# Three weight buffers and two result bank sets in the late first-layer tiles, shorter merges, and more gate writes in the routing phase

## The chip, the cores and the metric

The program runs on one core of one Trainium2 chip. The time is device microseconds of one execution, the median of several runs. The engines are PE (TensorE: matmuls; PEld: its weight loads), DVE (VectorE), ACT (ScalarE), POOL (GpSimd) and SP (SyncE, which issues most of the loads and stores). Each engine takes its instructions in the order of its program, and waits on semaphores that other engines or landed transfers raise. The core has 16 DMA engines that all queues share.

## What is computed

One step of a one-layer encoder for 1024 prompt tokens and 32 running tokens. The part that matters here is the last one, the PEER channel mixer: 16384 experts of one neuron each, of which each token uses 8 heads times 16.

```python
def peer_rows(xr, wq, k1, k2, u_tab, v_tab):
    q = (xr @ wq).astype(f32).reshape(L, PEER_HEADS, D_KEY)
    s1 = jnp.einsum('lhk,hnk->lhn', q[..., :HALF_KEY], k1.astype(f32))
    s2 = jnp.einsum('lhk,hnk->lhn', q[..., HALF_KEY:], k2.astype(f32))
    v1, i1 = lax.top_k(s1, PEER_TOPK)
    v2, i2 = lax.top_k(s2, PEER_TOPK)
    cand = (v1[..., :, None] + v2[..., None, :]).reshape(L, PEER_HEADS, PEER_TOPK * PEER_TOPK)
    best, flat = lax.top_k(cand, PEER_TOPK)
    ...
    expert = row * N_KEYS + col
    gate = jax.nn.softmax(best, axis=-1)
    act = jax.nn.gelu(jnp.einsum('lhkd,ld->lhk', jnp.take(u_tab, expert, axis=0), xr))
    coef = (gate * act).astype(xr.dtype)
    return jnp.einsum('lhk,lhkd->ld', coef, jnp.take(v_tab, expert, axis=0))
```

`peer_rows` is called for 128 tokens at a time. Everything before it (norm, projection, SSD scan, attention, output projection) and the final norm are not touched by the change.

## The kernel before

The 1056 tokens are nine tiles of 128 (the last has 32). The first six tiles (768 tokens) take a **dense** way: gelu(x U) is computed for all 16384 experts, 128 experts at a time (128 *first-layer tiles*), and stored in `scratch_hidden`; the gates go into a zeroed table `scratch_gates` in memory, at [expert, token]; at the end `coef = hidden * gate` is multiplied with V, 128 experts a step. The last three tiles take a **sparse** way: for each of 288 units POOL gathers 128 rows of 8 KB (`sparse_rows`, a *gather*, `Sparse.gather`), DVE takes a dot product (L1653, `dot`), ACT a gelu and a scale, and DVE adds the row times that coefficient (L1676, `add`). Six row buffers (`BUFS`) turn over: gather n waits until unit n-6 has been added (`consumed`).

Three phases matter, each closed by a barrier of all engines (a phase ends when the last engine is done and its transfers have landed).

- **Routing** (`routing_phase`). PE computes first-layer tiles 2 to 81 from weights that were split into a high and a low part earlier (`ReadyHidden`): 2 x 24 matmuls of 128x384 a tile. ACT takes the gelu of each half (L1481), and SP stores it. DVE meanwhile runs `tile(i)` for the nine token tiles (top 16 of 256 sums, indices, softmax); the exponential in the middle of it is ACT's, put after first-layer tile `EXP_AT[i]` of ACT's own program. After `tile(i)` for i = 1 to 6 comes `merge(i - 1)`: 128 instructions (L1816), one a slot, each of which compares one slot's expert with all 128 slots of the token and adds up the gates where they are equal, so that a token that picks an expert in two heads has both gates in one number. POOL then writes gates: a *gate write* (`Scatter.issue`, L1595) puts one slot of 128 tokens into `scratch_gates`. There are 6 x 128 = 768. Those of one head of one token tile (16) are a unit; a unit waits until its token tile is merged and until the unit of the head before it, of the same token tile, has landed. The order of the units is fixed, and POOL doesn't wait for PE between them: the loop over j in POOL's program only cuts the list, and how many it writes in this phase is `ROUTE_SCATTERS`.
- **Hidden** (`hidden_phase`). PE computes first-layer tiles 82 to 127 (46 tiles, class `Hidden`) from raw weights: SP loads 512 KB (`raw`), ACT makes the high part (`split_high`, L1475), DVE the low part (`split_low`, L1485). There are two buffers of each, and one set of result banks. DVE's program is, for each tile: the low part of the next tile, the adds of the tile before, this tile's dots. POOL's is, for each tile: its gathers (104 over 44 tiles, after 6 ahead), then its share of the gate writes (`HIDDEN_SCATTERS` is the total by the end of the phase).
- **Value** (`value_phase`). Two passes of 128 steps, for three token tiles each. A step loads 512 KB of V, 192 KB of gates and 192 KB of hidden values (SP, four buffers), and does 18 matmuls of 128x512. DVE's program has in each step, beside the splits and the product with the gates, the adds and dots of the sparse units. POOL does 80 gathers over pass 1 and the rest over pass 2; the remaining gate writes are spread over the first 122 steps. Ahead of pass 2, SP waits until all gates of its three token tiles have landed, and everything that SP would load after that stands behind this wait.

## Time and profile before

| | us |
|---|---|
| median of 3 runs (lowest, highest) | 3616.11 (3609.99, 3622.79) |
| the profiled execution | 3617.78 |
| its span, first to last instruction | 3616.0 |

| stretch of the profiled execution | us from the start |
|---|---|
| routing: first matmul to last | 1230.9 to 1907.7 |
| POOL's gate writes in it | 1341.8 to 1855.2 |
| hidden: POOL's first gather to its last gate write | 1915.7 to 2385.7 |
| hidden: first matmul to last | 1921.0 to 2372.1 |
| value: POOL's first write, first matmul | 2396.2, 2411.0 |
| last matmul of pass 1, first of pass 2 | 2960.5, 2981.9 |
| end | 3616.0 |

The profile is of one execution, and times count from its first instruction. A line tells an engine, the line of the kernel, the tiles written and read, the count, the busy time and the mean of one, and how long the engine sat idle before these instructions and what ended that. An engine that is idle costs nothing unless the end of the phase waits for it.

### The profile page before, as it was taken

How to read it: one execution, taken by the hardware profiler on the slowest of the kernel's cores; microseconds unless marked ns; L12 is line 12 of the kernel's file. 1: busy time of each engine (PE TensorE's matmuls, PEld its weight loads, DVE VectorE, ACT ScalarE, POOL GpSimd, SP SyncE). 2: the span in 40 equal slices, each digit the busy share in tenths (PEclk: the TensorE clock that was granted, in tenths of full speed). 3: DMA queues.
4: the chain of work that ended last, by engine and by line, in shares of the span. 5: the costliest groups of instructions: out<-in, count | busy, mean ns of one | idle time of the engine just before them, and what ended most of it. 6: DMA issues, size and time to landing. Idle time of an engine off the chain costs nothing. (4 is left out here: it accounts for less than half of the span.)

```text
span 3616.0 us, 47705 instructions
## 1 busy us (share of the span) xinstructions
PE 3232.4 (89%) x16719; PEld 2814.9 (78%) x16719; DVE 2486.7 (69%) x5833; ACT 1074.8 (30%) x2014; POOL 1816.8 (50%) x1506
## 2 busy tenths in 40 slices
PE   4999778989899899999998898859999979979998
PEld 3999654445699899999998888848877757767666
DVE  4921845554288897777765667648878859978995
ACT  2322223444222111111112222224433325333343
POOL 4882067600230017777734788858888863323320
PEclk9999868999999999999999999979999989999999
DMA  4794159703394255555557899979999989999995
GB/s 171 286 354 176 66 200 318 264 1 105 127 405 172 81 171 168 175 176 168 172 178 286 328 350 354 338 281 368 353 350 357 353 306 367 403 382 403 400 372 173
DMA packets 291078, 945.32 MB, mean 261 GB/s; under 512 B 55456, under 2 KB 156960, under 8 KB 232000
## 3 DMA queue, kind: packets, MB, share of 16 engines
q1 hardware_dynamic: 186240, 457.68, 35.9%
q0 software_dynamic: 102912, 478.63, 35.4%
q10 hardware_dynamic: 1728, 6.49, 0.4%
q8 instruction: 110, 1.80, 0.2%
q14 instruction: 88, 0.72, 0.1%
HBM read 742.76 MB, written 199.45 MB: 261 GB/s over the span
## 5 line engine op out<-in xcount | busy, mean ns | idle before, releaser
L1595 POOL DMA_INDIRECT scratch_gates<-routes_merged,routes_at x768 | 942.2, 1227 | 594.0 <-DVE mixed L1816 321.0
L2044 PE MATMUL val_acc<-n_hi 128*128 128x512 f32 x1536 | 614.8, 400 | 139.1 <-DVE n_lo L2079 135.4
L2045 PE MATMUL val_acc<-n_lo,n_hi 128*128 128x512 f32 x1536 | 606.2, 395 | 0.0
L2046 PE MATMUL val_acc<-n_hi,n_lo 128*128 128x512 f32 x1536 | 605.8, 394 | 0.0
L1642 POOL DMA_INDIRECT sparse_rows<-in_uv_rows,routes_at x256 | 373.0, 1457 | 448.4 <-DVE mixed L1676 335.7
L1653 DVE CUSTOM_DVE_ANT_0 sparse_rows<-sparse_rows,mixed 128x1024 f32<-128x1024 f32 x288 | 350.6, 1221 | 206.1 <-DMA sparse_rows<-in_uv_rows,routes_at 186.2
L2044 PEld LDWEIGHTS val_acc<-n_hi 128*128 128x128 f32 x1536 | 293.0, 191 | 235.2 <-DVE n_lo L2068 154.3
L122 PE MATMUL route_hidden<-n_hi,route_u_both 128*128 128x384 f32 x1280 | 432.5, 338 | 12.0 <-DMA route_u_both<-scratch_u_split 12.0
L123 PE MATMUL route_hidden<-n_lo,route_u_both 128*128 128x384 f32 x1280 | 434.1, 339 | 0.0
L124 PE MATMUL route_hidden<-n_hi,route_u_both 128*128 128x384 f32 x1280 | 432.7, 338 | 0.0
L1676 DVE SCALAR_TENSOR_TENSOR mixed<-sparse_rows,sparse_coef,mixed 128x1024 f32<-128x1024 f32 x288 | 363.8, 1280 | 10.6 <-ACT sparse_coef L1667 10.5
L2046 PEld LDWEIGHTS val_acc<-n_hi,n_lo 128*128 128x128 f32 x1536 | 293.2, 191 | 63.4
L2045 PEld LDWEIGHTS val_acc<-n_lo,n_hi 128*128 128x128 f32 x1536 | 293.6, 191 | 58.8
L2068 DVE TENSOR_TENSOR n_lo<-val_v_raw,n_hi 128x1024 fp32r<-128x1024 f32 x256 | 312.2, 1219 | 37.1 <-ACT n_hi L2016 37.1
L2016 ACT ACTIVATE n_hi<-val_v_raw 128x1024 fp32r<-128x1024 f32 x256 | 268.6, 1049 | 196.6 <-PE val_acc L2046 132.0
L122 PE MATMUL hid_hidden<-n_hi,hid_u_hi 128*128 128x384 f32 x736 | 259.2, 352 | 55.1 <-DVE hid_u_lo L1485 55.1
L123 PE MATMUL hid_hidden<-n_lo,hid_u_hi 128*128 128x384 f32 x736 | 254.9, 346 | 0.0
L124 PE MATMUL hid_hidden<-n_hi,hid_u_lo 128*128 128x384 f32 x736 | 254.4, 346 | 0.0
L122 PEld LDWEIGHTS route_hidden<-n_hi,route_u_both 128*128 128x128 f32 x1280 | 241.1, 188 | 12.3 <-DMA route_u_both<-scratch_u_split 12.3
L1481 ACT ACTIVATE route_hidden_out<-route_hidden 128x384 f32<-128x384 f32 x160 | 78.7, 492 | 565.2 <-PE route_hidden L124 565.1
L124 PEld LDWEIGHTS route_hidden<-n_hi,route_u_both 128*128 128x128 f32 x1280 | 241.2, 188 | 0.0
L123 PEld LDWEIGHTS route_hidden<-n_lo,route_u_both 128*128 128x128 f32 x1280 | 241.1, 188 | 0.0
(296 smaller groups left out, 6074.8 us busy)
## 6 DMA issues: line engine op xcount, KB each, us to landing
val_v_raw<-in_v_rows SPq DMA_DIRECT2D x256, 512.0 KB, 6.9
route_u_both<-scratch_u_split SPq DMA_DIRECT2D x80, 1024.0 KB, 5.7
scratch_gates<-mixed POOLq DMA_DIRECT2D x96, 512.0 KB, 51.8
val_gate<-scratch_gates SPq DMA_DIRECT2D x256, 192.0 KB, 7.9
val_coef<-scratch_hidden SPq DMA_DIRECT2D x256, 192.0 KB, 7.8
scratch_u_split<-inproj_u_both POOLq DMA_DIRECT2D x40, 1024.0 KB, 5.1
scratch_u_split<-sb_u_both POOLq DMA_DIRECT2D x40, 1024.0 KB, 5.2
scratch_hidden<-route_hidden_out SPq DMA_DIRECT2D x160, 192.0 KB
```

The source lines that it names most:

```text
L122: nc.tensor.matmul(out, w_hi[:, k, :], x_hi[:, k, tok], start=(k == 0), stop=False)
L123: nc.tensor.matmul(out, w_hi[:, k, :], x_lo[:, k, tok], start=False, stop=False)
L124: last = nc.tensor.matmul(out, w_lo[:, k, :], x_hi[:, k, tok], start=False, stop=(k == DC - 1))
L1595: pool.indirect_dma_start(self.t["gates"].rearrange("c r (l o) -> (c r l) o", o=1), bass.IndirectOffsetOnAxis(ap=self.routes.at[:, i, slot ...
L1642: pool.indirect_dma_start(self.rows[:, n % BUFS], None, self.t["uv_rows"], bass.IndirectOffsetOnAxis(ap=self.index(u, s), axis=0)).then_in ...
L1653: self.nc.vector.tensor_tensor_reduce(row, row, self.x[u], 1.0, 0.0, ALU.mult, ALU.add, self.hidden[:, u, s:s + 1]).then_inc(self.dotted, 1)
L1676: self.nc.vector.scalar_tensor_tensor(self.y[u], self.rows[:, n % BUFS, D:], self.coef[:, u, s:s + 1], self.y[u], ALU.mult, ALU.add).then_ ...
L2016: nc.scalar.activation(v_hi[:, s], v_raw[:, s], ACT.Copy).then_inc(v_split, 1)
L2044: nc.tensor.matmul(out, c_hi[:, s, tok], v_hi[:, s, to], start=(j == 0), stop=False)
L2045: nc.tensor.matmul(out, c_hi[:, s, tok], v_lo[:, s, to], start=False, stop=False)
L2046: last = nc.tensor.matmul(out, c_lo[:, s, tok], v_hi[:, s, to], start=False, stop=(j == KEYS - 1))
L2068: nc.vector.tensor_tensor(v_lo[:, s], v_raw[:, s], v_hi[:, s].bitcast(F32), ALU.subtract).then_inc(v_ready, 1)
```

## The change

Four edits. (1) In the hidden phase three buffers of raw, high and low weights in place of two (`U_DEEP`): three loads and three high parts stand ahead of the loop, each later one is issued three tiles ahead, and DVE makes the low part two tiles ahead. (2) In the routing and the hidden phase two sets of result banks, so that PE may start a tile while the gelu of the tile before is still to come. (3) A merge is a copy of the first head's 16 gates and 112 instructions: a slot of head h sums over the first 16 (h + 1) slots alone. The units of one token tile are written in the order of the heads, so the last one written holds the whole sum. (4) `EXP_AT` is earlier, 440 gate writes stand in the routing phase in place of 350, and 560 are done by the end of the hidden phase in place of 500: 120 in the hidden phase in place of 150, and 208 in the value phase in place of 268.

```diff
--- before.py
+++ after.py
@@ -72,12 +72,14 @@
 LATE = KEYS - EARLY
 BUFS = 6
 VB = 4
+U_DEEP = 3
 ZERO_COLS = 1024
 ZERO_DMAS = KEYS * P * DENSE // (P * ZERO_COLS)
 SAME_ROWS = 8
-EXP_AT = (3, 7, 18, 29, 40, 51, 62, 73, 77)
-SCATTER_FROM, ROUTE_SCATTERS = 17, 350
-HIDDEN_SCATTERS = 500
+MERGES = 1 + HK - TOPK
+EXP_AT = (2, 5, 13, 20, 28, 36, 44, 52, 56)
+SCATTER_FROM, ROUTE_SCATTERS = 12, 440
+HIDDEN_SCATTERS = 560
 HIDDEN_UNITS, FIRST_PASS_UNITS = 104, 80
 FIRST_SPLITS = 40
 
@@ -1445,20 +1447,28 @@
 class Hidden:
 
 
-    def __init__(self, nc, t, sb, ps, sem, x_hi, x_lo, base, tiles, acc=None):
-        self.nc, self.t, self.x_hi, self.x_lo, self.base, self.tiles = nc, t, x_hi, x_lo, base, tiles
-        self.raw = sb("u_raw", [P, 2, DC, P])
-        self.hi, self.lo = sb("u_hi", [P, 2, DC, P], F32R), sb("u_lo", [P, 2, DC, P], F32R)
+    def __init__(self, nc, t, sb, ps, sem, x_hi, x_lo, base, tiles, acc=None, deep=2):
+        self.nc, self.t, self.x_hi, self.x_lo, self.base, self.tiles, self.deep = nc, t, x_hi, x_lo, base, tiles, deep
+        self.raw = sb("u_raw", [P, deep, DC, P])
+        self.hi, self.lo = sb("u_hi", [P, deep, DC, P], F32R), sb("u_lo", [P, deep, DC, P], F32R)
+        self.banks = 2 if acc is None else 1
+        self.acc = ps("hidden", [P, 2, ND, 512]) if acc is None else acc[:].unsqueeze(1)
+        self.landed = [sem(f"u_landed{u}") for u in range(deep)]
+        self.split, self.ready = sem("u_split"), sem("u_ready")
+        self.outputs(sb, sem)
+
...
+    def bank(self, j, n):
+        return self.acc[:, j % self.banks, n, :NBD]
+
     def load(self, sp, j):
-        if j >= 2:
-            sp.wait_ge(self.ready, j - 1)
-        sp.dma_start(self.raw[:, j % 2], self.t["peer_u"][j + self.base]).then_inc(self.landed[j % 2], 16)
+        if j >= self.deep:
+            sp.wait_ge(self.ready, j - self.deep + 1)
+        sp.dma_start(self.raw[:, j % self.deep], self.t["peer_u"][j + self.base]).then_inc(self.landed[j % self.deep], 16)
 
     def store(self, sp, j, n):
         sp.wait_ge(self.activated, ND * j + n + 1)
@@ -1469,28 +1479,32 @@
             sp.wait_ge(self.stored[u], 16 * ND * ((tiles + 1 - u) // 2))
 
     def split_high(self, act, j):
-        act.wait_ge(self.landed[j % 2], 16 * (j // 2) + 16)
-        if j >= 2:
-            act.wait_ge(self.products, ND * (j - 1))
-        self.nc.scalar.activation(self.hi[:, j % 2], self.raw[:, j % 2], ACT.Copy).then_inc(self.split, 1)
+        at = j % self.deep
+        act.wait_ge(self.landed[at], 16 * (j // self.deep) + 16)
+        if j >= self.deep:
+            act.wait_ge(self.products, ND * (j - self.deep + 1))
+        self.nc.scalar.activation(self.hi[:, at], self.raw[:, at], ACT.Copy).then_inc(self.split, 1)
 
...
+    def products_of(self, pe, j, n, hi, lo):
+        if j >= self.banks:
+            pe.wait_ge(self.activated, ND * (j - self.banks) + n + 1)
+        project(self.nc, self.bank(j, n), hi, lo, self.x_hi, self.x_lo, n, NBD).then_inc(self.products, 1)
 
     def multiply(self, pe, j, n):
         if n == 0:
             pe.wait_ge(self.ready, j + 1)
-        if j >= 1:
-            pe.wait_ge(self.activated, ND * (j - 1) + n + 1)
-        project(self.nc, self.acc[:, n, :NBD], self.hi[:, j % 2], self.lo[:, j % 2], self.x_hi, self.x_lo, n, NBD).then_inc(self.products, 1)
+        self.products_of(pe, j, n, self.hi[:, j % self.deep], self.lo[:, j % self.deep])
 
 
...
@@ -1589,7 +1598,7 @@
         for i, h, k in self.units[self.done:self.done + count]:
             slot = h * TOPK + k
             if k == 0:
-                pool.wait_ge(self.routes.merged_ready, HK * (i + 1))
+                pool.wait_ge(self.routes.merged_ready, MERGES * (i + 1))
                 if h:
                     pool.wait_ge(self.routes.scattered[i], 16 * TOPK * h)
             pool.indirect_dma_start(self.t["gates"].rearrange("c r (l o) -> (c r l) o", o=1),
@@ -1809,12 +1818,14 @@
 
                 def merge(i):
 
-                    for slot in range(HK):
-                        row = same[:, slot % SAME_ROWS]
-                        if i or slot >= SAME_ROWS:
-                            dve.wait_ge(routes.merged_ready, HK * i + slot - SAME_ROWS + 1)
-                        nc.vector.scalar_tensor_tensor(row, expert[:, i], expert[:, i, slot:slot + 1], routes.gate[:, i],
-                                                       ALU.is_equal, ALU.mult,
+                    nc.vector.tensor_copy(routes.merged[:, i, :TOPK], routes.gate[:, i, :TOPK]).then_inc(routes.merged_ready, 1)
+                    for slot in range(TOPK, HK):
+                        n = MERGES * i + slot - TOPK + 1
+                        upto = slice(0, slot // TOPK * TOPK + TOPK)
+                        if n > SAME_ROWS:
+                            dve.wait_ge(routes.merged_ready, n - SAME_ROWS + 1)
+                        nc.vector.scalar_tensor_tensor(same[:, n % SAME_ROWS, upto], expert[:, i, upto], expert[:, i, slot:slot + 1],
+                                                       routes.gate[:, i, upto], ALU.is_equal, ALU.mult,
                                                        accum_out=routes.merged[:, i, slot:slot + 1]).then_inc(routes.merged_ready, 1)
 
                 dve.wait_ge(ids_landed, 16)
@@ -1828,19 +1839,19 @@
 
 
     with phase(nc, "hid") as (sb, ps, sem, blk):
-        make = Hidden(nc, t, sb, ps, sem, x_hi, x_lo, EARLY, LATE)
+        make = Hidden(nc, t, sb, ps, sem, x_hi, x_lo, EARLY, LATE, deep=U_DEEP)
         scatters = spread_evenly(HIDDEN_SCATTERS - scatter.done, LATE)
         cleared = sem("cleared")
         with blk as block:
             @block.sync
             def _(sp):
-                make.load(sp, 0)
-                make.load(sp, 1)
+                for j in range(U_DEEP):
+                    make.load(sp, j)
                 for a in range(1, GROUPS):
                     sp.dma_start(sparse.x[2][SAMPLE * a:SAMPLE * a + SAMPLE], sparse.x[2][:SAMPLE]).then_inc(sparse.packed, 16)
                 for j in range(LATE):
-                    if j + 2 < LATE:
-                        make.load(sp, j + 2)
+                    if j + U_DEEP < LATE:
+                        make.load(sp, j + U_DEEP)
                     for n in range(ND):
                         make.store(sp, j, n)
                 make.sync_end(sp, LATE)
@@ -1864,9 +1875,10 @@
                 nc.vector.memset(sparse.y[2][2 * SAMPLE:], 0.0).then_inc(cleared, 1)
                 dve.wait_ge(cleared, 2)
                 make.split_low(nc.vector, dve, 0)
+                make.split_low(nc.vector, dve, 1)
                 for j in range(LATE):
-                    if j + 1 < LATE:
-                        make.split_low(nc.vector, dve, j + 1)
+                    if j + 2 < LATE:
+                        make.split_low(nc.vector, dve, j + 2)
                     if j >= 1:
                         sparse.add(dve, uses[j - 1])
                     sparse.dot(dve, uses[j])
@@ -1874,15 +1886,15 @@
             @block.scalar
             def _(act):
                 act.preload_act_table_set("gelu_and_others")
-                make.split_high(act, 0)
-                make.split_high(act, 1)
+                for j in range(U_DEEP):
+                    make.split_high(act, j)
                 for j in range(LATE):
                     make.activate(act, j, 0)
                     if j >= 1:
                         sparse.activate(act, uses[j - 1])
                     make.activate(act, j, 1)
-                    if j + 2 < LATE:
-                        make.split_high(act, j + 2)
+                    if j + U_DEEP < LATE:
+                        make.split_high(act, j + U_DEEP)
 
 
 def value_phase(nc, t, sparse, scatter, routes, mixed, n_hi, n_lo):
```

On POOL, the end of the routing phase and the start of the hidden phase (L1595: gate writes; L1642: gathers). Before:

```order
L1595 DMA scratch_gates<-routes_merged,routes_at 12582912x1 x350
L1707 UNCONDITIONAL_BRANCH
L108 ISA
L1854 UNCONDITIONAL_BRANCH
L1642 DMA sparse_rows<-in_uv_rows,routes_at 128x2048 x8
L1595 DMA scratch_gates<-routes_merged,routes_at 12582912x1 x3
L1642 DMA sparse_rows<-in_uv_rows,routes_packed_at 128x2048
```

and after (L1604: gate writes; L1651: gathers):

```order
L1604 DMA scratch_gates<-routes_merged,routes_at 12582912x1 x440
L1716 UNCONDITIONAL_BRANCH
L110 ISA
L1865 UNCONDITIONAL_BRANCH
L1651 DMA sparse_rows<-in_uv_rows,routes_at 128x2048 x8
L1604 DMA scratch_gates<-routes_merged,routes_at 12582912x1 x2
L1651 DMA sparse_rows<-in_uv_rows,routes_packed_at 128x2048
```

90 gate writes moved ahead of the phase's end; between the gathers of the hidden phase stand two or three where three or four stood.

On DVE, the merge that follows a token tile in the routing phase (L1816 before). Before:

```order
L1803 SCALAR_TENSOR_TENSOR routes_at<-route_expert,routes_token_ids 128x128
L1806 TENSOR_TENSOR routes_gate<-route_shifted,route_total 128x128
L1816 SCALAR_TENSOR_TENSOR mixed,routes_merged<-route_expert,routes_gate 128x128 x128
L1763 TENSOR_TENSOR route_wide_buf<-top_v 128x2048
L1767 MAX route_best_v<-route_wide_buf 128x8 x8
```

and after:

```order
L1815 TENSOR_TENSOR routes_gate<-route_shifted,route_total 128x128
L1821 COPY routes_merged<-routes_gate 128x16
L1827 SCALAR_TENSOR_TENSOR mixed,routes_merged<-route_expert,routes_gate 128x32 x16
L1827 SCALAR_TENSOR_TENSOR mixed,routes_merged<-route_expert,routes_gate 128x48 x16
L1827 SCALAR_TENSOR_TENSOR mixed,routes_merged<-route_expert,routes_gate 128x64 x16
L1827 SCALAR_TENSOR_TENSOR mixed,routes_merged<-route_expert,routes_gate 128x80 x16
L1827 SCALAR_TENSOR_TENSOR mixed,routes_merged<-route_expert,routes_gate 128x96 x16
L1827 SCALAR_TENSOR_TENSOR mixed,routes_merged<-route_expert,routes_gate 128x112 x16
L1827 SCALAR_TENSOR_TENSOR mixed,routes_merged<-route_expert,routes_gate 128x128 x16
L1772 TENSOR_TENSOR route_wide_buf<-top_v 128x2048
```

128 instructions 128 wide became a copy and 112 of 32 to 128, 80 wide in the mean.

On DVE, the start of the hidden phase (`hid_u_lo` is the low part of the weights, the ISA rows are the dots and the read of their sums). Before:

```order
L1485 TENSOR_TENSOR hid_u_lo<-hid_u_raw,hid_u_hi 128x1024 x2
L1653 ISA sparse_rows,sparse_hidden<-sparse_rows,mixed 128x1024
L1653 ISA sparse_hidden 128x1
L1653 ISA sparse_rows,sparse_hidden<-sparse_rows,mixed 128x1024
L1653 ISA sparse_hidden 128x1
L1485 TENSOR_TENSOR hid_u_lo<-hid_u_raw,hid_u_hi 128x1024
```

and after:

```order
L1497 TENSOR_TENSOR hid_u_lo<-hid_u_raw,hid_u_hi 128x1024 x3
L1662 ISA sparse_rows,sparse_hidden<-sparse_rows,mixed 128x1024
L1662 ISA sparse_hidden 128x1
L1662 ISA sparse_rows,sparse_hidden<-sparse_rows,mixed 128x1024
L1662 ISA sparse_hidden 128x1
L1497 TENSOR_TENSOR hid_u_lo<-hid_u_raw,hid_u_hi 128x1024
```

The low part that stands ahead of a tile's dots is now that of the tile after the next.

## Rows read from the trace of the kernel before

**Rows 1.** Page, 40 equal slices of the span: busy tenths of POOL and of DMA.
```profile
POOL 4882067600230017777734788858888863323320
DMA  4794159703394255555557899979999989999995
```

**Rows 2.** Page, the chain that ended last: share of the span by engine and line.
```profile
POOL scratch_gates L1595 9%; DMA val_coef<-scratch_hidden 5%; POOL sparse_rows L1642 3%; DVE n_lo L2068 2%; DVE mixed L1676 2%; DVE sparse_rows L1653 1%; PE val_acc L2044 1%; PE val_acc L2045 1%; PE val_acc L2046 1%; DVE val_coef L2074 1%; DVE n_lo L2079 1%; DMA out_y<-val_y 1%; SPq L1995 0%; DVE val_y L1966 0%; SPq L1992 0%
```

**Rows 3.** Stretches: length, PE, PEld, DVE, ACT, POOL busy (count), PE clock, DMA share, GB/s.
```profile
1341.78:1855.20 513.42, 513.42 (x2927) 513.42 (x2926) 369.62 (x1748) 74.43 (x137) 384.88 (x350) 1.00 0.57 173
1915.65:2360.80 445.15, 400.58 (x2160) 395.46 (x2160) 297.67 (x354) 121.12 (x340) 344.19 (x242) 0.95 0.92 341
2360.80:2396.15 35.35, 8.71 (x49) 8.38 (x48) 6.07 (x6) 2.12 (x7) 19.61 (x19) 0.72 0.51 183
2411.00:2961.00 550.00, 532.29 (x2286) 435.91 (x2286) 449.73 (x614) 215.60 (x409) 438.71 (x336) 0.98 0.97 351
2961.00:2982.00 21.00, 0.11 (x1) 0.14 (x1) 2.41 (x4) 1.58 (x2) 8.11 (x9) 0.56 0.75 286
2982.00:3520.00 538.00, 476.44 (x1966) 369.49 (x1967) 483.12 (x659) 216.13 (x444) 164.44 (x100) 0.97 0.99 389
```

**Rows 4.** POOL in time, routing phase: start, length, instruction, [idle before it <- releaser].
```profile
1341.78 2.26 POOL L1595 DMA_INDIRECT scratch_gates<-routes_merged,routes_at  x1 [315.17 <-DVE mixed L1816]
...
1522.87 1.06 POOL L1595 DMA_INDIRECT scratch_gates<-routes_merged,routes_at  x1 [0.31 <-issue]
...
1525.61 2.73 POOL L1595 DMA_INDIRECT scratch_gates<-routes_merged,routes_at  x1 [0.30 <-issue]
...
1837.64 0.97 POOL L1595 DMA_INDIRECT scratch_gates<-routes_merged,routes_at  x1 [5.34 <-DMA scratch_gates<-routes_merged,routes_at]
...
1915.65 0.99 POOL L1642 DMA_INDIRECT sparse_rows<-in_uv_rows,routes_at  x1 [60.47 <-DMA routes_packed_at<-routes_at]
```

**Rows 5.** DVE in time, routing phase: end of token tile 0, end of the first merge.
```profile
1269.48 0.29 DVE L1796 TENSOR_REDUCE route_total<-route_shifted 128x8 f32<-128x128 f32 x1 [8.90 <-ACT route_shifted L1734]
...
1340.84 2.28 DVE L1763 TENSOR_TENSOR route_wide_buf<-top_v 128x2048 f32<-128x2048 f32 x1
```

**Rows 6.** Groups by line: name, count | busy us, mean ns | idle before, releasers.
```profile
L1816 DVE SCALAR_TENSOR_TENSOR mixed<-route_expert,routes_gate 128x128 f32<-128x128 f32 x768 | 210.4, 347 | 0.9 <-DVE routes_gate L1806 0.8
L1676 DVE SCALAR_TENSOR_TENSOR mixed<-sparse_rows,sparse_coef,mixed 128x1024 f32<-128x1024 f32 x288 | 363.8, 1280 | 10.6 <-ACT sparse_coef L1667 10.5
```

**Rows 7.** The routing phase's matmuls of one line: ns least/median/most, first and last start.
```profile
L124 PE MATMUL route_hidden<-n_hi,route_u_both x1280: 331/338/522, 1231.7 to 1907.3; 128*128 128x384 f32 x183
```

**Rows 8.** Groups of POOL in the hidden phase, as Rows 6.
```profile
L1595 POOL DMA_INDIRECT scratch_gates<-routes_merged,routes_at x150 | 208.0, 1386 | 58.3 <-issue 45.1 <-DMA scratch_gates<-routes_merged,routes_at 13.2
L1642 POOL DMA_INDIRECT sparse_rows<-in_uv_rows,routes_at x98 | 138.8, 1417 | 104.8 <-DMA routes_packed_at<-routes_at 60.5 <-issue 27.4 <-DVE mixed L1676 16.9
```

**Rows 9.** Hidden phase: PE's first matmul line, and the low part's waiters.
```profile
L122 PE MATMUL hid_hidden<-n_hi,hid_u_hi 128*128 128x384 f32 x736 | 259.2, 352 | 55.1 <-DVE hid_u_lo L1485 55.1
```

**Rows 10.** Last dot of the hidden phase on DVE; POOL's last gather and writes there.
```profile
2360.84 1.29 DVE L1653 CUSTOM_DVE_ANT_0 sparse_rows<-sparse_rows,mixed 128x1024 f32<-128x1024 f32 x1 [3.71 <-DMA sparse_rows<-in_uv_rows,routes_at]
...
2371.90 0.95 POOL L1642 DMA_INDIRECT sparse_rows<-in_uv_rows,routes_at  x1 [0.30 <-issue]
...
2384.69 0.97 POOL L1595 DMA_INDIRECT scratch_gates<-routes_merged,routes_at  x1 [0.30 <-issue]
2396.15 0.97 POOL L1595 DMA_INDIRECT scratch_gates<-routes_merged,routes_at  x1 [10.49 <-POOLq L108]
```

**Rows 11.** Groups of POOL in the value phase's first pass, as Rows 6.
```profile
L1595 POOL DMA_INDIRECT scratch_gates<-routes_merged,routes_at x268 | 349.4, 1304 | 92.0 <-issue 81.5 <-POOLq L108 10.5
```

**Rows 12.** Between the passes: SP's issues, then PE, in time.
```profile
2939.81 0.60 SPq L1998 DMA_DIRECT2D val_coef<-scratch_hidden  x1
2970.37 0.33 SPq L1992 DMA_DIRECT2D val_v_raw<-in_v_rows  x1
```

**Rows 13.** Between the passes: PE's first matmul of pass 2.
```profile
2981.89 0.77 PE L2044 MATMUL val_acc<-n_hi 128*128 128x512 f32 x1 [21.02 <-DVE n_lo L2079]
```

More of the change, by code:

```diff
@@ L1517, in multiply @@
             pe.wait_ge(self.landed[j % 2], 16 * (j // 2) + 16)
[L1518 to L1520 removed]
+        self.products_of(pe, j, n, self.both[:, j % 2, 0], self.both[:, j % 2, 1])
 class Presplit:
```

23 lines of the change are left out of this document (8 added, 15 removed).

## The prediction

> **What bounds the kernel now.** I read the slices of the page first. POOL stands at 7 to 8 tenths from slice 14 to slice 32 with one dip, and DMA at 9 from slice 21 on [rows 1]. Then the chain that ended last: its largest part is POOL's gate writes, 9% of the span, where PE's matmuls have 1% each [rows 2]. So I asked, stretch by stretch, whether POOL, DMA or PE sets the end.
>
> *Routing.* PE is busy for the whole of 513.42 us while POOL writes 350 gates [rows 3]. A tile costs PE (1907.3 - 1231.7) / 80 = 8.45 us [rows 7]. POOL starts at 1341.78, when the first merge is done, ends at 1915.65 - 60.47 = 1855.2, and then waits for the end of the phase [rows 4]. PE sets the end; POOL has some 50 us to spare before PE's last matmul.
>
> *Hidden.* From the first gather to the last dot 445.15 us pass, in which PE needs 46 tiles x 8.45 = 389; it waits 55.1 us for low parts [rows 3, 9]. Those stand in DVE's program behind dots, and dots wait for gathers: the last one came 3.71 us late [rows 10]. POOL's gathers have 0.30 us ahead of them almost always, which is its issue time, not a wait [rows 8]. So POOL is full: 110 gathers x (1.417 + 0.30) = 189 and 150 writes x (1.386 + 0.30) = 253, with 15 for the first turn of the buffers and 13.2 of waits for landed units [rows 8] make 470, against 2385.66 - 1915.65 = 470.0 measured [rows 4, 10]. DMA is close behind: 0.92 x 445.15 = 410 us of work [rows 3].
>
> *Value, pass 1.* 550 us for 128 steps, 4.30 a step. DMA is at 0.97 and POOL is full too [rows 3]; its part is worked out below. At the end SP waits from 2940.4 to 2970.4 for the last gates [rows 12], and PE stands still for 21.02 us [rows 13].
>
> *Value, pass 2.* No gate writes are left; DMA is at 0.99 with 389 GB/s [rows 3]. The change doesn't touch it.
>
> **The change, part by part.** The sum is made against the profiled execution, 3617.78 us, 1.7 above the median.
>
> *Narrower merges, earlier exponentials: POOL starts 18 us earlier.* An instruction of a merge costs 210.4 / 768 = 0.274 us at 128 columns, so a merge 35.1 [rows 6]. From 128 to 1024 columns this kind of instruction goes from 347 to 1280 ns, 1.04 ns a column [rows 6]; 80 columns in the mean give 0.274 - 48 x 0.00104 = 0.224, and 112 of them 25.1; the copy of 16 columns adds 0.1. In place of 35.1 that is 25.2 (bounds: 30.7 if width costs nothing, 21.9 if it goes with the width). DVE had waited 8.90 us for the first exponential until 1269.48, and reached the end of the first merge 71.36 us later [rows 5]. The exponential now comes one tile (8.45) earlier, within that wait; the next one two tiles earlier, ahead of DVE's need. So the first merge ends at 1340.84 - 8.45 - 9.9 = 1322.5 and POOL starts at 1323.6. Tile and merge together now take about 60 us, and `EXP_AT` asks for one in 7 or 8 tiles (59 or 68 us), so ACT doesn't stand before an unready exponential, and PE doesn't behind ACT. Were it otherwise, the second bank set would cover one tile.
>
> *90 more writes in the routing phase: +54 us.* The 350 writes took 513.4 us. An undisturbed one is 0.97 + 0.30 = 1.27 [rows 4], 444.5 in all; the other 69 are waits for landed units (like the 5.34 at 1837.64) and writes that took up to 2.73 while DVE ran the wide instructions of a token tile [rows 4]. After, POOL meets one more token tile (+6), two more units of one and the same token tile in a row (+10), shorter merges (-3): 82. 440 x 1.27 + 82 = 641, and POOL ends at 1323.6 + 641 = 1964.6, 57 us after PE's last matmul. The hidden phase begins when its last write has landed and the barrier is through: I take the 5.3 of a unit's wait, between 1.4 and the 10.5 that followed the hidden phase's last write [rows 4, 10]. First gather at 1970 in place of 1915.65: **+54** (42 to 62). PE idles; nothing hides it, because the hidden phase waits for POOL.
>
> *30 fewer writes in the hidden phase, three buffers: -33 us.* POOL's part to the last dot falls by 28 of the 30 writes, 28 x 1.686 = 47, and by the two unit waits (12.6), to 385. DMA's work doesn't fall, but for some 4 us of the writes: 406. DMA becomes the bound. At 0.985 in place of 0.92 that is 412 or so: 445 - 414 = 31 saved. The tail behind the last dot (35.35, in it ten writes, now eight) gives 2.5. The floor is POOL's: 60 + 2.5 saved; the least is 15, if 0.92 is all that DMA gives. The third buffer and the second low part ahead take PE's 55 us of waits apart from DVE's stalls, but PE then has 23 us of slack behind DMA and ends where the gathers let it: 0 by itself. So has the second bank set: in routing PE has no idle time to give [rows 3]. The third load stands ahead of three short copies on SP and the third low part ahead of the first dot on DVE; both pass within the burst of the first six gathers. What hides them is DMA, and if gathers were not late, they would be worth up to the 55.
>
> *60 fewer writes in pass 1: -23 us.* POOL had 438.71 + 336 x 0.30 = 540 us of work in those 550 [rows 3], loses 60 x (1.304 + 0.30) = 96 [rows 11], and is no longer full; its last write comes some nine steps before the end, so SP doesn't wait, and PE's 21.02 goes but for 4 (the adds between the passes stay): -17. The 550 us are at 0.97 of DMA already; they can give 0.015 x 550 = 8, of which I take 6. Bounds -8 and -34 (the second at pass 2's rate).
>
> *Sum.* 3617.8 + 54 - 33 - 23 = 3615.8: **3616 us**. The added writes are paid where POOL comes to hold up PE, and are earned back only as far as DMA, close behind POOL, lets them.
>
> *A rule against the trace.* A write at the end of a merge (1522.87) took 1.06 us where others took 0.97 [rows 4]; the first write took 2.26, beside a token tile's first instruction of 128x2048 on DVE (1340.84 to 1343.12) [rows 4, 5]. The 2.26 fits that; the 1.06 doesn't, since merges have two inputs too and follow each other without a gap. By the rule five shorter merges would give POOL 5 x 10 = 50 us, and the sum would be 3566, as in B; by the rows they give 3, which is in the sum.
>
> **The rivals.**
>
> *A. DMA speeds up once POOL lets it: 3580.* With no gate writes about, pass 2 moves 389 GB/s at 0.99, where hidden and pass 1 have 341 / 0.92 = 371 and 351 / 0.97 = 362 [rows 3]. If the writes are what slows the others and fewer of them free DMA, hidden comes to 445 - 55 and 2.5 less in the tail, and pass 1 gives 34: 3617.8 + 54 - 57.5 - 34 = 3580. For it: the three rates fall in the order of the writes per us. Against: only a fifth of them goes.
>
> *B. POOL's writes in routing run free of DVE: 3566.* The last exponential stands after tile 56, at 1231.7 + 57 x 8.45 = 1713, in place of tile 77, at 1891 [rows 7], so DVE is done that much earlier, and merges are shorter. If of the 69 us only the landed-unit waits stay (eight of at most 5.3 each, some 32 in all), POOL ends at 1323.6 + 559 + 32 = 1915, and the phase grows by 4 instead of 54: 3617.8 + 4 - 33 - 23 = 3566. Against: the seven token tiles are all still there, and each has its wide instructions.
>
> *C. Slower: DMA at 0.92 is already full in hidden: 3640.* Transfers of 8 KB, 4 KB and 1.5 KB rows mixed with stores may have no better share. Then POOL's freed time turns into waits of gathers for `consumed`, and hidden gives only the unit waits (12.6) and the tail (2.5), pass 1 only the stall (17): 3617.8 + 54 - 15 - 17 = 3640. It decides if hidden's DMA share stays at or under 0.94. For it: hidden's 341 GB/s is the lowest rate of the three long stretches; against: pass 1, with the same two queues, has 0.97 [rows 3].
>
> *D. The merges don't get shorter.* With 0.274 at any width a merge is 30.7, POOL starts 5.5 later: 3621. The change then doesn't do there what it says, and little follows.
>
> **How the numbers follow.** A measurement of this kernel can tell some 0.3%, 10.8 us, from no change: 3605 to 3627 is "within". The forecast has 0.40, and D 0.05, both within; A 0.25 and B 0.10 are faster; C 0.20 is slower. So faster 0.35, same 0.45, slower 0.20. The three terms' own bounds put the forecast between 3590 and 3640. The range reaches down to A, and up over C: 3579 to 3642; it leaves out B and the ends of A and C, under 2 in 10.
>
> **What would show it.** In the routing phase: merges of about 25 us, POOL's first write near 1324, 440 writes with spacings of 1.27 to 1.46, its last near 1964, and PE idle from 1908 to some 1975. In hidden: 435 to 460 us from first gather to the barrier in place of 2396.15 - 1915.65 = 480.5, DMA at 0.97 or more up to the last dot, gathers of POOL that wait for the adds now and then, no waits of PE for low parts early, some late. In pass 1: no gap of 21 us at the end, SP not held. I would be wrong with POOL ending at 1920 or at 1990 in routing, a hidden phase of 470 or of 420, or PE's 21 us still there. If ACT waits for DVE before an exponential, the routing phase grows by something that I have not priced.

## The result, and the profile after

The changed kernel takes 3558.86 us (four runs, 3550.71 to 3566.19) against 3616.82 (3609.99 to 3622.79) for the kernel before in the same comparison: a ratio of 0.9842 (95% interval 0.9821 to 0.9862). The forecast was 3616, its range ended at 3579. The profiled execution took 3562.68 us, 3560.9 of them span. Stretch by stretch, both from their profiled executions:

| stretch | before | after | difference | forecast |
|---|---|---|---|---|
| start to routing's first matmul | 1230.9 | 1240.2 | +9.3 | 0 |
| to POOL's first gather (routing) | 684.8 | 729.9 | +45.2 | +54 |
| to POOL's first gate write of the value phase (hidden) | 480.5 | 425.2 | -55.3 | -33 |
| to the first value matmul | 14.9 | 14.2 | -0.6 | 0 |
| to PE's last step of pass 1 (127 steps, and the stall ahead of the 128th) | 570.9 | 520.2 | -50.6 | -23 |
| to the end | 634.1 | 631.1 | -3.0 | 0 |
| span | 3616.0 | 3560.9 | -55.1 | -2 |

The first row is no effect of the change: nothing ahead of routing was edited, and the kernel with the new counts alone (e2 below), which is the kernel before up to there, starts routing at 1240.4; the other runs start it between 1234.3 and 1241.4.

One label in the table of the kernel before needs setting right: the matmul at 2981.89 is not the first of pass 2 but the first of the 128th and last step of pass 1 (2286 matmuls, 127 steps of 18, stand ahead of it). DVE's program takes each step's product with the gates ahead of the split that the step before needs, so SP's wait for the last gates holds PE one step early.

The chain of waits of the changed kernel (shares of the span, by engine, then by line; the line numbers have moved: gate writes L1604, gathers L1651, merges L1827):

```profile
PE 18%; DVE 7%; DMA 5%; issue 1%; SPq 1%; DVEq 0%; ACT 0%
PE val_acc L2056 6%; PE val_acc L2058 6%; PE val_acc L2057 6%; DMA val_coef<-scratch_hidden 5%; DVE n_lo L2080 2%; DVE mixed L1685 2%; DVE sparse_rows L1662 1%; DVE n_lo L2091 1%; DVE val_coef L2086 1%; DMA out_y<-val_y 0%; SPq L2007 0%; DVE val_y L1978 0%; SPq L2004 0%; DVE val_y L1968 0%; SPq L1991 0%
```

In [rows 2] POOL's gate writes led with 9%, and each matmul line had 1%. Now the gate writes are gone from the list and the three matmul lines of the value phase have 6% each: pass 1 is PE's. Both lists reach back only to the start of the value phase, so they say nothing of routing and hidden.

The same three long stretches as in [rows 3], in the same columns (hidden, pass 1, pass 2):

```profile
1970.10:2378.05 407.95, 390.85 (x2208) 389.61 (x2208) 303.67 (x360) 123.16 (x347) 323.89 (x221) 0.98 1.00 380
2409.50:2929.00 519.50, 519.47 (x2283) 430.25 (x2284) 456.62 (x621) 220.42 (x415) 383.55 (x285) 1.00 1.02 384
2929.00:3467.00 538.00, 480.35 (x1980) 375.37 (x1979) 482.11 (x657) 215.75 (x442) 164.15 (x100) 0.97 1.00 388
```

PE is busy for 519.47 of 519.50 us in pass 1, and DMA moves 384 GB/s where it moved 351; in hidden 380 where it moved 341. The share that stood at 0.92 and 0.97 is now 1.00 and 1.02. The lull in which SP waits is not what makes the difference: up to 2930, ahead of it, pass 1 before had 0.98 and 356, and up to 2910 it now has 1.02 and 387. Pass 2 is what it was.

POOL in time, at routing's end and at hidden's end:

```profile
1332.36 2.26 POOL L1604 DMA_INDIRECT scratch_gates<-routes_merged,routes_at  x1 [297.28 <-DVE mixed L1827]
...
1963.02 0.97 POOL L1604 DMA_INDIRECT scratch_gates<-routes_merged,routes_at  x1 [0.30 <-issue]
1970.13 0.99 POOL L1651 DMA_INDIRECT sparse_rows<-in_uv_rows,routes_at  x1 [6.14 <-POOLq L110]
...
2388.28 0.97 POOL L1604 DMA_INDIRECT scratch_gates<-routes_merged,routes_at  x1 [0.30 <-issue]
2395.29 0.97 POOL L1604 DMA_INDIRECT scratch_gates<-routes_merged,routes_at  x1 [6.05 <-POOLq L110]
```

PE across the end of routing:

```profile
1915.52 0.34 PE L126 MATMUL route_hidden<-n_hi,route_u_both 128*128 128x384 f32 x1
1975.44 0.69 PE L124 MATMUL hid_hidden<-n_hi,hid_u_hi 128*128 128x384 f32 x1 [59.58 <-DVE hid_u_lo L1497]
```

POOL starts 1332.36 - 1240.18 = 92.2 us after the phase's first matmul, in place of 110.9 [rows 4]; its last write starts 47.5 us after PE's last matmul there, and PE idles for 59.58. The forecast had 57 for the first and 67 for the second (1908 to 1975). That its last write (1964) and PE's restart (1975) come out to the microsecond is luck: the phase began 9.3 us later than before, and its growth was forecast 9 too large.

The merges, by form (the columns of [rows 6]; widest and narrowest):

```profile
L1827 DVE SCALAR_TENSOR_TENSOR mixed<-route_expert,routes_gate 128x128 f32<-128x128 f32 x96 | 26.6, 341 | 0.0
...
L1827 DVE SCALAR_TENSOR_TENSOR mixed<-route_expert,routes_gate 128x32 f32<-128x32 f32 x96 | 17.4, 246 | 0.0
```

That is (341 - 246) / 96 = 0.99 ns a column, where 1.04 was taken.

POOL's groups in hidden (1970 to 2396), then in pass 1, in the columns of [rows 6]:

```profile
L1604 POOL DMA_INDIRECT scratch_gates<-routes_merged,routes_at x121 | 172.1, 1422 | 42.6 <-issue 36.6 <-POOLq L110 6.0
L1651 POOL DMA_INDIRECT sparse_rows<-in_uv_rows,routes_at x98 | 142.0, 1449 | 51.3 <-issue 26.2 <-DVE mixed L1685 19.0 <-POOLq L110 6.1
```
```profile
L1604 POOL DMA_INDIRECT scratch_gates<-routes_merged,routes_at x207 | 280.4, 1354 | 63.2 <-issue 63.2
L1651 POOL DMA_INDIRECT sparse_rows<-in_uv_rows,routes_at x70 | 92.4, 1321 | 72.8 <-DVE mixed L1685 59.9 <-issue 12.8
```

In hidden POOL is as full as before [rows 8]: apart from the changes of phase (POOLq) and 19.0 us for the adds (16.9 before), its idle time is issue. The 13.2 us of waits for landed units are gone, and each instruction takes 32 to 36 ns more. In pass 1 it now waits 59.9 us for the adds (L1685) to free row buffers: it has room there, where before it had 21.6 us of such waits.

### The profile page after: what moved, and what is told of

It is laid out like the page before. It is cut to its first block and busy times, and to the rows that moved or that the text cites. A ratio compares the mean times of both kernels' runs of the same rounds, so it can differ in the third digit from the quotient of the medians.

```text
span 3560.9 us, 47516 instructions
## 1 busy us (share of the span) xinstructions
PE 3205.9 (90%) x16719; PEld 2802.8 (79%) x16719; DVE 2421.5 (68%) x5647; ACT 1075.7 (30%) x2014; POOL 1803.7 (51%) x1506
## 5 line engine op out<-in xcount | busy, mean ns | idle before, releaser
L1604 POOL DMA_INDIRECT scratch_gates<-routes_merged,routes_at x768 | 920.3, 1198 | 566.9 <-DVE mixed L1827 302.9
L2056 PE MATMUL val_acc<-n_hi 128*128 128x512 f32 x1536 | 611.7, 398 | 98.6 <-DVE n_lo L2091 95.6
L1651 POOL DMA_INDIRECT sparse_rows<-in_uv_rows,routes_at x256 | 379.1, 1481 | 423.2 <-DVE mixed L1685 371.0
L1662 DVE CUSTOM_DVE_ANT_0 sparse_rows<-sparse_rows,mixed 128x1024 f32<-128x1024 f32 x288 | 349.7, 1218 | 79.8 <-DMA sparse_rows<-in_uv_rows,routes_at 72.6
L1685 DVE SCALAR_TENSOR_TENSOR mixed<-sparse_rows,sparse_coef,mixed 128x1024 f32<-128x1024 f32 x288 | 363.8, 1280 | 5.7 <-ACT sparse_coef L1676 5.6
L124 PE MATMUL hid_hidden<-n_hi,hid_u_hi 128*128 128x384 f32 x736 | 251.1, 341 | 61.8 <-DVE hid_u_lo L1497 61.8
```

What stands on the lines that cost most here:

```text
L124: nc.tensor.matmul(out, w_hi[:, k, :], x_hi[:, k, tok], start=(k == 0), stop=False)
L1604: pool.indirect_dma_start(self.t["gates"].rearrange("c r (l o) -> (c r l) o", o=1), bass.IndirectOffsetOnAxis(ap=self.routes.at[:, i, slot ...
L1651: pool.indirect_dma_start(self.rows[:, n % BUFS], None, self.t["uv_rows"], bass.IndirectOffsetOnAxis(ap=self.index(u, s), axis=0)).then_in ...
L1662: self.nc.vector.tensor_tensor_reduce(row, row, self.x[u], 1.0, 0.0, ALU.mult, ALU.add, self.hidden[:, u, s:s + 1]).then_inc(self.dotted, 1)
L1685: self.nc.vector.scalar_tensor_tensor(self.y[u], self.rows[:, n % BUFS, D:], self.coef[:, u, s:s + 1], self.y[u], ALU.mult, ALU.add).then_ ...
L2056: nc.tensor.matmul(out, c_hi[:, s, tok], v_hi[:, s, to], start=(j == 0), stop=False)
```

## The experiments

Two theories were to be told apart. **Issue**: hidden and pass 1 were bound by the time that POOL spends on issuing gate writes and gathers, and DMA's high share was no limit. **Load**: the gate writes burden DMA, so that fewer of them make it faster (the forecast's rival A). Beside them stood the buffers, which the forecast had put at zero. The ratio is to the runs of the kernel before that were taken together with each kernel. The columns below: hidden from POOL's first gather to the first value matmul; pass 1, with its stall, from DVE's first low split of the coefficients to the 129th (L2091, L2079 before).

| kernel | median us | ratio to before, 95% | hidden | pass 1 |
|---|---|---|---|---|
| before | 3616.82 | | 495.4 | 574.1 |
| after | 3558.86 | 0.9842 (0.9821 to 0.9862) | 439.4 | 520.3 |
| e1, old counts | 3613.11 | 0.9998 (0.9977 to 1.002) | 489.3 | 571.4 |
| e2, counts only | 3586.83 | 0.9922 (0.9892 to 0.9952) | 437.2 | 520.5 |
| e4, POOL busy | 3612.77 | 0.9998 (0.9979 to 1.0016) | 439.7 | 574.4 |
| e5, DMA busy | 3554.17 | 0.9832 (0.9794 to 0.9871) | 436.6 | 518.4 |
| i1, merge early | 3512.45 | 0.9714 (0.9698 to 0.9731) | 430.4 | 519.6 |
| i2, i1 with 460 | 3517.58 | 0.9716 (0.9699 to 0.9733) | 423.1 | 520.1 |
| i3, i2, two buffers | 3522.18 | 0.9739 (0.9723 to 0.9756) | 425.3 | 521.0 |
| i4, 446 and 540 | 3505.67 | 0.9706 (0.9670 to 0.9743) | 422.6 | 528.6 |
| i5, 446 and 520 | 3520.36 | 0.9751 (0.9713 to 0.9789) | 420.6 | 547.8 |

### Which part of the change is it?

The changed kernel with the old counts:

```diff
-SCATTER_FROM, ROUTE_SCATTERS = 12, 440
-HIDDEN_SCATTERS = 560
+SCATTER_FROM, ROUTE_SCATTERS = 12, 350
+HIDDEN_SCATTERS = 500
```

> The changed kernel with the old counts of gate writes (350 by the end of the routing phase, 500 by the end of the hidden phase); narrower merges, earlier exponentials, three weight buffers and two bank sets stay. POOL's time as the bound: hidden again has 150 writes on POOL and stays at 470 to 480 us from the first gather to the first write of the value phase, pass 1 at some 571 with its stall, the routing phase ends with PE as before: 3610 to 3620 us. Buffers as the source of hidden's gain: hidden at some 430, so 3570 to 3580, though the number of writes is the old one.

The kernel before with the new counts:

```diff
-SCATTER_FROM, ROUTE_SCATTERS = 17, 350
-HIDDEN_SCATTERS = 500
+SCATTER_FROM, ROUTE_SCATTERS = 17, 440
+HIDDEN_SCATTERS = 560
```

> The kernel before with the new counts alone (440 and 560): wide merges, late exponentials, two buffers, one bank set. POOL's time as the bound: the routing phase grows by some 64 us (POOL starts 18 us later than in the changed kernel), hidden gives some 45 to 55 and pass 1 some 50, so 3570 to 3585. Buffers as the source of hidden's gain: hidden stays at 465 to 480, so 3610 to 3620.

With the old counts nothing is left of the gain: 0.9998. Hidden and pass 1 of that kernel (the columns of [rows 3]) read like those of before, with three buffers and two bank sets in place:

```profile
1921.10:2366.00 444.90, 403.37 (x2208) 397.52 (x2208) 303.94 (x360) 122.49 (x347) 342.55 (x245) 0.96 0.94 346
2410.40:2956.00 545.60, 527.79 (x2286) 432.03 (x2286) 450.66 (x614) 215.16 (x409) 434.42 (x335) 0.99 0.97 353
```

With the new counts and nothing else, two buffers and one bank set included, hidden and pass 1 read like those of after:

```profile
1997.30:2415.00 417.70, 393.58 (x2208) 391.01 (x2208) 303.43 (x360) 123.09 (x347) 326.85 (x230) 0.98 0.99 379
2434.50:2954.00 519.50, 519.50 (x2285) 430.01 (x2286) 456.56 (x621) 220.63 (x415) 382.68 (x285) 1.00 1.01 384
```

So the counts make the gains, and the buffers make none that shows (e1's interval leaves them 8 us either way; its hidden stretch is 6 us shorter than before). The 3587 us lie just above what was expected: routing took 72 us more than before, not 64. What the other parts are worth shows in POOL's times in routing of this kernel:

```profile
1350.24 2.26 POOL L1595 DMA_INDIRECT scratch_gates<-routes_merged,routes_at  x1 [314.76 <-DVE mixed L1816]
...
1990.18 0.97 POOL L1595 DMA_INDIRECT scratch_gates<-routes_merged,routes_at  x1 [0.30 <-issue]
1997.29 0.99 POOL L1642 DMA_INDIRECT sparse_rows<-in_uv_rows,routes_at  x1 [6.15 <-POOLq L108]
```

The first gather comes 27 us later than in the changed kernel (1970.13; both phases began within 0.3 us of each other): 18 of them because POOL starts at 1350.24 in place of 1332.36, the other 9 while it writes. This is the gain of the merges and exponentials, and it counts only because 440 writes make POOL the end of the phase; with 350 it is hidden.

### POOL's time, or the load on DMA?

The first kernel takes POOL's time without a transfer, the second makes the transfers without POOL's time. Both start from the changed kernel.

```diff
...
                         scatter.issue(pool, scatters[g])
+                        if g < KEYS - 6 and g % 2 == 0:
+                            for n in range(2 * g, 2 * g + 4):
+                                if n >= 2:
+                                    pool.wait_ge(idled, n - 1)
+                                nc.gpsimd.memset(idle_row[:1, n % 2], 0.0).then_inc(idled, 1)
...
```

> The changed kernel with 61 groups of four memsets (one partition, 440 columns) put into POOL's program among the gate writes of the value phase's pass 1: some 2 us of POOL per group, as much as the 60 gate writes that the change took out of that pass, and no transfer. POOL's time as the bound: pass 1 goes from 520 back to 560 to 580 and the stall at its end returns, so 3600 to 3625 us. The writes' load on DMA as the bound: no change, 3555 to 3566.

```diff
...
                         sp.dma_start(coef[:, s], t["hidden"][j, :, tok]).then_inc(h_landed[s], 16)
+                        if g < KEYS - 6 and g % 2 == 0:
+                            sp.dma_start(t["spare"][:, j:j + 1], routes.gate[:, 0, :1], allow_slow_non_contiguous=True).then_inc(spare_landed, 16)
...
```

> The changed kernel with 61 more writes in pass 1, each of 128 single elements of 4 bytes, 512 bytes apart in memory, issued by SP's queue instead of POOL: the transfer without POOL's time. The writes' load on DMA as the bound: pass 1 goes back towards 570, so 3595 to 3615 us. POOL's time as the bound: 3555 to 3570.

Pass 1 with the memsets, as a stretch, and POOL's groups in it:

```profile
2410.50:2958.80 548.30, 529.57 (x2286) 433.69 (x2286) 450.23 (x614) 215.95 (x409) 462.27 (x514) 0.98 0.96 351
```
```profile
L1604 POOL DMA_INDIRECT scratch_gates<-routes_merged,routes_at x204 | 268.3, 1315 | 60.3 <-issue 60.3
L2080 POOL MEMSET val_idle_row<- 1x440 f32 x236 | 98.6, 456 | 0.0
L1651 POOL DMA_INDIRECT sparse_rows<-in_uv_rows,routes_at x67 | 87.7, 1309 | 36.3 <-DVE mixed L1685 21.6 <-issue 14.7
```

And PE ahead of its last step of pass 1, in time:

```profile
2958.38 0.39 PE L2060 MATMUL val_acc<-n_hi,n_lo 128*128 128x512 f32 x1
2981.66 0.76 PE L2058 MATMUL val_acc<-n_hi 128*128 128x512 f32 x1 [22.89 <-DVE n_lo L2098]
```

How POOL's time reaches PE shows on DVE, whose dots stand in its program between the splits that PE needs. The dots of pass 1 and what they waited for, in the kernel before, in the changed one and with the memsets:

```profile
L1653 DVE CUSTOM_DVE_ANT_0 sparse_rows<-sparse_rows,mixed 128x1024 f32<-128x1024 f32 x79 | 96.5, 1221 | 77.5 <-DMA sparse_rows<-in_uv_rows,routes_at 71.5 <-DMA sparse_rows<-in_uv_rows,routes_packed_at 6.0
L1662 DVE CUSTOM_DVE_ANT_0 sparse_rows<-sparse_rows,mixed 128x1024 f32<-128x1024 f32 x80 | 97.4, 1217 | 0.0
L1662 DVE CUSTOM_DVE_ANT_0 sparse_rows<-sparse_rows,mixed 128x1024 f32<-128x1024 f32 x79 | 96.3, 1219 | 75.3 <-DMA sparse_rows<-in_uv_rows,routes_at 65.9 <-DMA sparse_rows<-in_uv_rows,routes_packed_at 9.4
```

Where POOL is full its gathers come late, the dots wait for them, and the splits behind the dots come late to PE. One dot costs the same in all three (1217 to 1221 ns), so the memsets do not act by slowing DVE.

98.6 us of POOL, as much as 60 gate writes cost (60 x (1.304 + 0.30) = 96 [rows 11]), bring back the whole of what the change had gained in pass 1: 574.4 us as before, DMA at 0.96 and 351 GB/s as before, and the stall of 22.89 (21.02 in [rows 13]). POOL's wait for the adds falls from 59.9 to 21.6. No byte was added: that DMA moved less was POOL's doing.

With the 61 writes on SP's queue, 59 of them in this stretch, pass 1 stays where it was, at full PE and 384 GB/s (the stretch, and the transfers in the listing of DMA issues by line):

```profile
2405.30:2925.00 519.70, 519.70 (x2282) 430.21 (x2283) 457.58 (x622) 220.55 (x415) 383.09 (x285) 1.00 1.02 384
```
```profile
scratch_spare<-routes_gate SPq DMA_DIRECT2D x59, 0.5 KB
```

The 3554 us lie 1 under the expected 3555 to 3570. So the load theory falls for pass 1. A limit remains: these writes went from another queue and 512 bytes apart to one small table, the gate writes to random places, and a cost of random places alone isn't excluded; but the memsets leave nothing for it to explain. For hidden no stand-in was run. That POOL's time sets its pace too is argued from the counts (e1, e2), from POOL's instructions, issue and few waits, which fill the phase to its last write and got no cheaper one by one with fewer writes, and from DVE's dots there, which waited 128.6 us for gathers before and 79.8 after.

### Is there more?

If POOL's issue is the currency, then the 92 us for which POOL waits for the first merge are the largest sum left. The merge of a token tile can stand right behind that tile, and a unit of head h needs only the merge up to head h:

```diff
-EXP_AT = (2, 5, 13, 20, 28, 36, 44, 52, 56)
-SCATTER_FROM, ROUTE_SCATTERS = 12, 440
+EXP_AT = (1, 8, 15, 22, 29, 37, 44, 48, 52)
+SCATTER_FROM, ROUTE_SCATTERS = 4, 440
...
-                pool.wait_ge(self.routes.merged_ready, MERGES * (i + 1))
+                pool.wait_ge(self.routes.merged_ready, MERGES * i + 1 + TOPK * h)
...
-                    if 1 <= i <= DENSE_TILES:
-                        merge(i - 1)
+                    if i < DENSE_TILES:
+                        merge(i)
```

> The changed kernel, with each merge right behind its own token tile instead of behind the next one, and a gate write that waits for the merge of its own head alone; the exponentials stand after tiles 1, 8, 15, 22, 29, 37, 44, 48 and 52. If POOL's late start is what holds PE's idle time of 59.6 us behind the routing phase: the first write comes some 32 us after the phase's first matmul in place of 93, POOL is done before PE, PE's idle time falls to the 12 to 15 of a mere phase change, and the time is 3505 to 3525 us. If POOL's writes are slowed by DVE's token tiles by as much as they start earlier (they now lie beside all nine): PE still idles 40 to 55 us, 3540 to 3560.

POOL at the start and the end of routing, and PE at its end:

```profile
1270.37 1.05 POOL L1604 DMA_INDIRECT scratch_gates<-routes_merged,routes_at  x1 [236.85 <-DVE mixed L1827]
...
1904.79 0.96 POOL L1604 DMA_INDIRECT scratch_gates<-routes_merged,routes_at  x1 [0.30 <-issue]
1922.80 0.99 POOL L1651 DMA_INDIRECT sparse_rows<-in_uv_rows,routes_at  x1 [17.05 <-DMA routes_packed_at<-routes_at]
```
```profile
1914.46 0.33 PE L126 MATMUL route_hidden<-n_hi,route_u_both 128*128 128x384 f32 x1
1927.81 0.69 PE L124 MATMUL hid_hidden<-n_hi,hid_u_hi 128*128 128x384 f32 x1 [13.02 <-DVE hid_u_lo L1497]
```

POOL starts 32.5 us after the phase's first matmul in place of 92.2, ends ahead of PE, and PE's idle time falls from 59.58 to 13.02, as expected. The 3512.45 us (0.9714) beat both kernels: 46 us under the changed one, by the medians as by the ratios.

The next three move writes about on top of this. i2 sets `ROUTE_SCATTERS` to 460; i3 is i2 with two weight buffers and one low part ahead (`U_DEEP = 2`, and the low part of tile j + 1 in DVE's loop); i4 and i5 set `ROUTE_SCATTERS` to 446 and `HIDDEN_SCATTERS` to 540 and 520.

> As i1_merge_early, with 460 writes by the end of the routing phase instead of 440, so that 100 are left for the hidden phase. If POOL has room in routing and its 120 writes are what makes the hidden phase end 27 us after PE's last matmul: another 8 to 20 us, 3490 to 3512. If the hidden phase's end hangs on the gathers and their dots instead: equal to i1_merge_early within 6 us; if routing is full, slower than it by up to 15.

> As i2_merge_early_460, but the hidden phase has two weight buffers and one low part ahead, as the kernel before. In e2_counts_only two buffers cost nothing while POOL was full. If they are covered by POOL alone: with POOL no longer full PE waits for low parts again, 8 to 25 us slower than i2_merge_early_460. If two buffers are enough anyway: equal within 5 us.

> As i1_merge_early, with 446 writes by the end of the routing phase and 540 by the end of the hidden phase: 94 writes in the hidden phase, 228 in pass 1. In pass 1 of i1_merge_early POOL waited 62 us for the adds to free row buffers, and 20 more writes take some 33 us; so pass 1 should stay with PE at 520 us, and the hidden phase, whose end came 8 us earlier with 100 writes in i2_merge_early_460, gives 8 to 11: 3500 to 3508 us. If DMA, at 1.01 of its time in pass 1, has no room for 20 more writes: pass 1 grows by 10 or more, so 3512 or above.

> As i4_446_540, with 520 by the end of the hidden phase: 74 writes there, 248 in pass 1, some 66 us of POOL more in pass 1 than in i1_merge_early, about all of the 62 that POOL waited there. If those 62 us are room that can be used in full: pass 1 within 8 us of 520, and the hidden phase a few us shorter still, 3495 to 3510. If POOL becomes the bound before its waits are used up: pass 1 at 535 to 550 with a stall for the last gates, 3515 to 3535.

i2 can't be told from i1 by its runs. Its trace shows that routing is full at 440: 20 more writes cost PE 16 us there (29.5 idle in place of 13.0), and hidden gives 7.3 back. With two buffers PE waits as long as with three (the matmul group of hidden in i2, then in i3; almost all of either wait is the phase change):

```profile
L124 PE MATMUL hid_hidden<-n_hi,hid_u_hi 128*128 128x384 f32 x736 | 250.8, 341 | 29.5 <-DVE hid_u_lo L1497 29.5
```
```profile
L124 PE MATMUL hid_hidden<-n_hi,hid_u_hi 128*128 128x384 f32 x736 | 250.8, 341 | 30.1 <-DVE hid_u_lo L1497 30.1
```

The traces show some 2 us between i2 and i3 in hidden and 1 in pass 1; the medians differ by 4.6, with intervals that overlap, though every run of i3 (3520.21 and up) is above every run of i2 (3517.66 and down). So two buffers were enough with 100 writes too, or cost some 5 us; the 8 to 25 of the rival in that expectation did not come. i4 has the lowest median, but can't be told from i1: hidden is 8 us shorter and pass 1 with its end 9 us longer. Its last gates now land late enough to hold PE for 4.5 us ahead of the last step. Its median lies in the expected 3500 to 3508, but pass 1 was to stay at 520 for that, and did not. In i5 the stall is back in full:

```profile
2862.94 0.39 PE L2058 MATMUL val_acc<-n_hi,n_lo 128*128 128x512 f32 x1
2884.57 0.76 PE L2056 MATMUL val_acc<-n_hi 128*128 128x512 f32 x1 [21.24 <-DVE n_lo L2091]
```

With 248 writes in pass 1 the last of them ends on POOL at 2871.4, when PE is done with 127 of the 128 steps, and until it has landed SP loads nothing; the steps themselves hardly grew (523 us for the 127). The expectation that all of POOL's 62 us of waits are room was wrong: some 21 us of waits for the adds stay where POOL is full, here (21.4) as in e4 (21.6) and before.

## Why the prediction was wrong

**Step by step.** *Merges and start*: a merge was to cost 25.2 and costs 25.2 to 25.5; POOL was to start 18 us earlier and starts 18.7 earlier. Right. *Routing*: +54 forecast, +45.2 measured. 440 writes took 631.6 us (1332.36 to 1963.99) where 641 were taken: the extra beside 1.27 a write was 73 and not 82. Right in kind and sign, within its bounds. *Hidden*: -33 forecast, -55.3 measured. *Pass 1*: -23 forecast, -50.6 measured. Of these, the stall is 21 (17 forecast), and the 127 steps are 30 (6 forecast): 549.8 us before, 520.2 after. The two mis-sized terms make 49.9 of the 53 us by which the forecast's sum missed the profiled execution.

**The step that failed** is one sentence in each: "DMA becomes the bound" in hidden, and "they can give 0.015 x 550 = 8" in pass 1. Both took the busy share of the DMA engines, 0.92 and 0.97, as the part of a fixed rate that was used up. It was not: with POOL's time freed, the same transfers ran at 380 and 384 GB/s. The rows to read were the GB/s beside the shares: pass 2 with 0.99 at 389 against 0.97 at 351 [rows 3], so that 0.97 need not be near a limit (the passes differ in their transfers; e2 and e4 settle it for the same ones). The forecast saw that and gave it a rival (A, 0.25), with a cause for which e4 and e5 leave no room in pass 1, and only 34 us there.

In hidden, POOL's own floor was in the text and was nearly right: 60 saved to the last dot, and 2.5 in the tail. By the groups, 30 x (1.386 + 0.30) = 50.6 and 13.2 of unit waits went, and 4.4 of the last drain (10.49 before [rows 10], 6.05 after); dearer instructions and waits took some 13 back. In pass 1 the next bound was PE: 18 matmuls a step, 4.10 us, 520 for the 127 steps, the same within 0.4 us in e2 and e5. The forecast never worked that floor out, although [rows 3] has PE at 532 of 550; it stopped at DMA. 96 us of POOL removed gave 51, because PE came next.

POOL in hidden stood with little but 0.30 of issue ahead of its gathers [rows 8], and in pass 1 e4 shows that POOL's time and not the 16 DMA engines set the pace. The Trainium skill (Perfetto Trace Analysis, section "What "DMA-bound" means") names, among what a DMA-bound kernel is bound on, the DMA engines themselves and, apart from them, the issuing engine's sequencer, solid with descriptor generation. The trace of pass 1 before agrees: it shows the second under a share, 0.97, that looks like the first.

**Sums and readings that do not hold.** In [rows 1] POOL stands at 7 or 8 tenths from slice 16 to slice 32, with dips at 21, 22 and 27, and DMA at 9 from slice 24. A merge that goes with the width would cost 112 x 0.274 x 80 / 128 = 19.2, not 21.9. The 550 us of pass 1 hold 127 steps, 4.33 each. Pass 1's bound of -34 is not what pass 2's rate gives: 389 GB/s in place of 351 takes 54 us from the 550, with the stall's 17 on top. Rival A carries the same 34; by its own rule it comes to 3617.8 + 54 - 57.5 - 71 = 3543. Added up, the terms' bounds reach from 3563 to 3657; the 3590 to 3640 in the text is not worked out.

**The rivals.** A (3580) is right in that DMA sped up; its cause, the writes' own load, fell in pass 1. B (3566) is nearest in time, but only by chance: POOL did not end at 1915 but at 1964. C, that 0.92 is full, fell, and D too. The rule on the shared port fared as the rows had it: i1 puts one merge more (25 us of DVE) and one token tile more beside POOL's 440 writes than the changed kernel does, and they took 635.4 us against 631.6, their busy time 476.4 against 467.8. A lock that holds POOL off for the length of each merge instruction would have cost some 25 for that merge alone, an estimate from its length. The Trainium skill (SBUF — State Buffer, section "SBUF: two separate sides") has such a lock for a DVE operation with two SBUF inputs, against a GpSimd operation that reads SBUF; that descriptors can't be written meanwhile it says of DVE's two-port modes. The gate writes here do not show such a lock beside merges, where one took 1.06 us against 0.97 [rows 4].

**The buffers.** Costed at nothing, and worth nothing in e1 and e2, and at most some 5 us in i3. The forecast's reason, that gathers are late, was incomplete: in e2, where POOL's time is the bound, PE ends hidden later with two buffers (408.3 us after the first gather, where the changed kernel has 398.4), but the phase ends with POOL.

## What to carry to other kernels

A high busy share of DMA is not a bound until a stretch with the same kinds of transfer shows that its GB/s can't rise; where the engine that issues has only its issue time ahead of each instruction, count that engine's instructions and try its time as the bound. Then find the next floor in the same stretch (here PE's 4.10 us a step) before discounting the gain. Work that is moved costs what the destination has no room for: 90 writes in routing cost 45 us only because POOL started 92 us into the phase; in i1 it starts after 32.5, and routing takes 684.9 us, as before.

## What was not expected of the hardware

- The busy share of the 16 DMA engines can stand at 0.96 with 351 GB/s, and at 1.02 with 384, for the same transfers: e4 differs from the changed kernel in nothing but 98.6 us of memsets on POOL. The 4 KB packets of pass 1 took 187 ns in the mean in the kernel before, 179 in e4 and 168 in the changed kernel (159 in the median in all three), so part of the share is packets that take longer, and not bytes. Why they take longer when POOL is full was not tried.
- 61 transfers of 128 single elements each, on SP's queue, cost pass 1 nothing that shows (518.4 us against 520.3); 60 gate writes issued by POOL had cost it 54 in the same column (574.1 against 520.3).
- Memsets of one partition stood in for 60 indirect writes to within 1 us of pass 1 (574.4 against 574.1): for the pace of this stretch it mattered how long POOL was taken, and not by what.
